# Attention heads paired across the halves of the array, another order in the out stage, and a last product on one engine

## What was changed

It acts in three places. In the attention, the steps of both key heads become one: `both_scores` and `both_pv` alternate between the halves of the array from matmul to matmul, and ScalarE copies v's transposes before the second recurrence tile's sigmoids. In the out stage, the sum of group C moves ahead of two early jobs, all `unit_low` of the first three units move behind group C's scaling, two later ones and two `unit_high` move by a job or more, and the squares of x are added two jobs late. At the end, VectorE alone multiplies by the last norm in parts of 3, 3 and 2 tiles (before: three pairs on VectorE and one on GpSimd), and the middle part is stored from ScalarE's queue.

```diff
+FIN_PARTS = (slice(0, 3), slice(3, 6), slice(6, 8))
...
-MIX_ORDER = ("k", "v", "q0", "gate0", "q1", "vt", "gate1", "s1", "s2", "q2", "q3", "t1", "t2", "lg0", "s3", "pv1", "s4",
-             "pv2", "lg1", "t3", "sc0", "s5", "t4", "su0", "pv3", "sb0", "pv4", "t5", "sc1", "pv5", "su1", "sumA", "sb1",
+MIX_ORDER = ("k", "v", "q0", "gate0", "q1", "vt", "gate1", "both_s1", "q2", "q3", "t1", "t2", "lg0", "both_s3", "both_pv1",
+             "lg1", "t3", "sc0", "s5", "t4", "su0", "both_pv3", "sb0", "t5", "sc1", "pv5", "su1", "sumA", "sb1",
              "sumB")
...
@@ sync
-            for m, ready, n in ((slice(0, 2), result_by_dve, 1), (slice(2, 4), result_by_dve, 2), (slice(6, KD), result_by_pool, 1), (slice(4, 6), result_by_dve, 3)):
-                sp.wait_ge(ready, n)
-                sp.dma_start(outs["y"][:, m, :], fin[:, m, :]).then_inc(stored, 16)
...
+            for i, m in enumerate(FIN_PARTS):
+                if i % 2 == 0:
+                    sp.wait_ge(result_ready, i + 1)
+                    sp.dma_start(outs["y"][:, m, :], fin[:, m, :]).then_inc(stored, 16)
...
@@ gpsimd
-            pool.wait_ge(fin_rstd, 1)
-            pool.wait_ge(fin_gained, KD)
-            nc.gpsimd.tensor_tensor(fin[:, 6:8, :], fin[:, 6:8, :], rstd_l[:, 0:YW].unsqueeze(1).broadcast_to([P, 2, YW]),
-                                    ALU.mult).then_inc(result_by_pool, 1)
@@ scalar
             q_evac(1)
+            v_tokens()
             sigmoids(1)
-            v_tokens()
...
             for m in range(KD):
-                if m == 3:
-                    for u in to_split(-1):
-                        unit_high(u)
+                for u in {4: to_split(-1)[:1], 5: to_split(-1)[1:]}.get(m, ()):
+                    unit_high(u)
...
+            for i, m in enumerate(FIN_PARTS):
+                if i % 2:
+                    act.wait_ge(result_ready, i + 1)
+                    act.dma_start(outs["y"][:, m, :], fin[:, m, :]).then_inc(stored, 16)
@@ vector
             split_heads("AB")
-            unit_low(to_split(-2)[0])
-            unit_low(to_split(-2)[1])
             scale_group("C")
             split_heads("C")
-            unit_low(to_split(-2)[2])
+            for u in to_split(-2)[:3]:
+                unit_low(u)
...
-                for u in {1: to_split(-2)[3:4], 2: to_split(-2)[4:5], 5: to_split(-1)[:1], 6: to_split(-1)[1:]}.get(m, ()):
+                for u in {3: to_split(-2)[3:4], 4: to_split(-2)[4:5], 5: to_split(-1)[:1], 6: to_split(-1)[1:]}.get(m, ()):
                     unit_low(u)
...
-                if m > 1:
-                    x2_add(m - 1)
+                if 2 < m < KD - 1:
+                    x2_add(m - 2)
+            for m in range(KD - 3, KD - 1):
+                x2_add(m)
...
-            for m in range(0, 6, 2):
-                V.tensor_tensor(fin[:, m:m + 2, :], fin[:, m:m + 2, :], rstd_l[:, 0:YW].unsqueeze(1).broadcast_to([P, 2, YW]),
-                                ALU.mult).then_inc(result_by_dve, 1)
+            for m in FIN_PARTS:
+                V.tensor_tensor(fin[:, m, :], fin[:, m, :], rstd_l[:, 0:YW].unsqueeze(1).broadcast_to([P, m.stop - m.start, YW]),
+                                ALU.mult).then_inc(result_ready, 1)
@@ tensor
+            def both_scores(t):
                 if t == 1:
                     pe.wait_ge(z_read["V"], read_count("k"))
                     pe.wait_ge(rstd_p_ready, 2)
-                elif t == 2:
                     pe.wait_ge(vt_read, 1)
                 else:
-                    pe.wait_ge(probs_t_ready, t - 2)
...
+                    pe.wait_ge(probs_t_ready, t - 1)
+                c = first_head(t) % HG
+                pe.wait_ge(z_read["A"], read_count(f"q{c + 1}"))
+                for i in range(2):
+                    for g in range(G):
+                        ins = mm(bank[ATT_BANK[t + g]][:, i * 2 * WIN:(i + 1) * 2 * WIN], q_sb[rows(g), c + i, BACK:BACK + OWN],
+                                 k_sb[rows(g), HALO:HALO + 2 * WIN], start=True, stop=True)
+                        if i:
+                            ins.then_inc(scores_done, 1)
...
+            def both_pv(t):
+                pe.wait_ge(probs_t_ready, t + 1)
+                if t == 1:
+                    pe.wait_ge(lx_read, 6)
+                c = first_head(t) % HG
+                for s in range(2):
+                    for g in range(G):
+                        ins = mm(bank[5][rows(g), c * OWN:(c + 2) * OWN], v_tok[:, s, rows(g)], probs_t[(t + g) % 2][:, s, :],
+                                 start=(s == 0), stop=(s == 1))
+                        if s:
+                            ins.then_inc(pv_done, 1)
...
-            for m in EARLY_OUT[:2]:
+            for m in EARLY_OUT[:1]:
                 out_job(m, early_ks)
             group_sum("C")
-            for m in EARLY_OUT[2:]:
+            for m in EARLY_OUT[1:]:
                 out_job(m, early_ks)
```

More of the change, by code:

```diff
@@ L266, in build @@
             "up_done", "up_second_half_copied", "up_halves_added", "up_begun", "up_read", "silu_done", "y_ready"))
-        down_done, fin_ready, fin_squared, fin_gained, fin_summed, fin_rstd, result_by_dve, result_by_pool = (sem(n) for n in (
-            "down_done", "fin_ready", "fin_squared", "fin_gained", "fin_summed", "fin_rstd", "result_by_dve", "result_by_pool"))
+        down_done, fin_ready, fin_squared, fin_gained, fin_summed, fin_rstd, result_ready = (sem(n) for n in (
+            "down_done", "fin_ready", "fin_squared", "fin_gained", "fin_summed", "fin_rstd", "result_ready"))
         high_ready, y_high, y_low, y_whole = (sem(n) for n in ("unit_high_ready", "y_high_ready", "y_low_ready", "y_bf16_ready"))
@@ L415, in _ @@
             sp.dma_start(outs["ffn_tail"], ffn_tail[:, :, :]).then_inc(stored, 16)
-            for m, ready, n in ((slice(0, 2), result_by_dve, 1), (slice(2, 4), result_by_dve, 2), (slice(6, KD), result_by_pool, 1), (slice(4, 6), result_by_dve, 3)):
-                sp.wait_ge(ready, n)
-                sp.dma_start(outs["y"][:, m, :], fin[:, m, :]).then_inc(stored, 16)
-            sp.wait_ge(stored, 16 * 12)
+            for i, m in enumerate(FIN_PARTS):
+                if i % 2 == 0:
+                    sp.wait_ge(result_ready, i + 1)
+                    sp.dma_start(outs["y"][:, m, :], fin[:, m, :]).then_inc(stored, 16)
+            sp.wait_ge(stored, 16 * (8 + len(FIN_PARTS)))
         @block.gpsimd
@@ L1232, in v_transposes @@
                 ins.then_inc(vt_done, 1)
-            def scores(t):
-                ps = bank[ATT_BANK[t]]
+            def both_scores(t):
                 if t == 1:
@@ L1238, in scores, with small_scores @@
                     pe.wait_ge(rstd_p_ready, 2)
-                elif t == 2:
                     pe.wait_ge(vt_read, 1)
                 else:
-                    pe.wait_ge(probs_t_ready, t - 2)
[L1243 to L1254, removed]
+                    pe.wait_ge(probs_t_ready, t - 1)
[7 more added lines that the diff above has]
+                            ins.then_inc(scores_done, 1)
+            def small_scores(t):
+                ps = bank[ATT_BANK[t]]
+                pe.wait_ge(probs_t_ready, t - 2)
+                pe.wait_ge(q_small_ready, 2 * G)
+                for lo, hi, keys, own in ((0, WIN, k_sb[:, HALO:HALO + WIN], place["ck"]), (WIN, WIN + HALO, k_sb[:, 0:HALO], k_sb[:, KV - 2:KV])):
+                    mm(ps[:, lo:hi], q_halo[:, :], keys, start=True, stop=False)
+                    ins = mm(ps[:, lo:hi], q_own[:, :], own, start=False, stop=True)
                 ins.then_inc(scores_done, 1)
@@ L1268, in transposes, with small_pv @@
                 ins.then_inc(trans_done, 1)
-            def pv(t):
+            def both_pv(t):
[9 more added lines that the diff above has]
+                            ins.then_inc(pv_done, 1)
+            def small_pv(t):
                 b = t % 2
                 pe.wait_ge(probs_t_ready, t)
[L1273 to L1286, removed]
+                ps = bank[ATT_BANK[t]]
+                p1, p2 = probs_t[b][:, 0, 0:P], probs_t[b][0:HALO, 0, P:2 * P]
+                for g in range(G):
+                    for first, n, o, keys, more in ((32 * g, HG * HALO, 256, v_tok[:, 0, :], v_halo), (64 + 32 * g, HG, 264, place["cv"], v_own)):
+                        mm(ps[rows(g), o:o + n], keys[:, rows(g)], p1[:, first:first + n], start=True, stop=False)
+                        ins = mm(ps[rows(g), o:o + n], more[:, rows(g)], p2[:, first:first + n], start=False, stop=True)
                 ins.then_inc(pv_done, 1)
@@ L1310, in _ @@
                 else:
-                    {"s": scores, "t": transposes, "pv": pv}[step[:-1]](int(step[-1]))
+                    {"both_s": both_scores, "s": small_scores, "t": transposes, "both_pv": both_pv, "pv": small_pv}[step[:-1]](int(step[-1]))
             def out_job(m, ks):
```

## What the kernel has to compute

```python
h = rmsnorm(x, g_mix)
z = h @ w_in
...
s = jnp.einsum('bnqkgd,bnskd->bnkgqs', qb, kk).astype(jnp.float32) * (HEAD_DIM ** -0.5)
...
p = sink_softmax(s, sink).astype(v.dtype)
o = jnp.einsum('bnkgqs,bnskd->bnqkgd', p, vv).reshape(B, T, D_ATTN)
...
merged = jnp.concatenate([
    rmsnorm(a_out, g_out[:D_ATTN]),
    rmsnorm(b_out, g_out[D_ATTN:D_ATTN + D_LRU]),
    rmsnorm(c_out, g_out[D_ATTN + D_LRU:])], axis=-1)
x = x + merged @ w_out
up = rmsnorm(x, g_ffn) @ w_up
upc, ffn_buf_new = causal_conv(ffn_buf, up, ffn_conv_w)
u, gt = jnp.split(upc, 2, axis=-1)
x = x + (jax.nn.silu(gt) * u) @ w_down
...
y_prompt = rmsnorm(xp, g_final)
```

## Baseline

| what | before |
|---|---|
| time, median of 3 runs | 237.89 us (236.71 to 253.25) |
| the profiled execution's own time | 237.04 us |
| its span on the slowest core | 235.2 us |
| busy: PE, DVE, ACT, POOL | 204.9, 187.0, 155.2, 66.7 us |
| chain that ended last, by engine | PE 37%, DVE 28%, ACT 17%, DMA 6%, issue 5% |

### One profiled run, no edit

One profiled execution on the slowest core, in us unless ns is written; L12 is line 12 of the kernel. 1 busy time (PEld: TensorE's weight loads), 2 busy tenths in 40 slices (PEclk: granted clock), 3 DMA queues, 4 the chain that ended last, 5 costly groups with the idle time before them and its releaser, 6 DMA issues.

```text
span 235.2 us, 4624 instructions; the slowest of 8 cores (232.4 to 235.2 us)
## 1 busy us (share of the span) xinstructions
PE 204.9 (87%) x1700; PEld 184.9 (79%) x1700; DVE 187.0 (79%) x365; ACT 155.2 (66%) x328; POOL 66.7 (28%) x98
## 2 busy tenths in 40 slices
PE   0969489999999999879699999999999855999980
PEld 0747469986596879779698999999999754999980
DVE  0769997694397888896788999999999995999912
ACT  4556381715897973557479788898888885776701
POOL 4544930000022000000003121222122126699942
PEclk9999999999999999999999999999999999799998
DMA  5999951999994643929939999999999964630002
GB/s 158 205 311 295 332 168 33 314 298 318 343 327 157 178 162 118 115 79 294 316 118 293 309 293 375 327 348 350 331 317 323 328 220 154 195 147 3 0 0 91
DMA packets 18325, 53.19 MB, mean 226 GB/s; under 512 B 3040, under 2 KB 5984, under 8 KB 18304
## 3 DMA queue, kind: packets, MB, share of 16 engines
q1 hardware_dynamic: 18160, 52.90, 71.7%
q10 hardware_dynamic: 144, 0.00, 0.0%
HBM read 52.13 MB, written 0.90 MB: 225 GB/s over the span
## 4 chain that ended last, share of the span: by engine, by line
PE 37%; DVE 28%; ACT 17%; DMA 6%; issue 5%; POOL 3%; SPq 2%; DVEq 0%; ACTq 0%; POOLq 0%
PE psum L1158 12%; DVE late_slots_low L1051 9%; PE psum L1410 9%; DMA xl<-in_xl 6%; DVE early_slots_low L1051 5%; ACT highs L687 5%; PE psum L1415 4%; DVE psum L1100 3%; DVE region_a L1109 2%; PE psum L1222 2%; DVE region_a L1116 2%; ACT region_a L782 2%; POOL sq_l L445 2%; PE psum L1171 2%; PE psum L1359 2%
## 5 line engine op out<-in xcount | busy, mean ns | idle before, releaser
L1051 DVE TENSOR_TENSOR late_slots_low<-late_slots,highs 128x1024 bf16<-128x1024 f32 (+1 forms) x35 | 42.3, 1226 | 0.0
L687 ACT ACTIVATE highs<-late_slots 128x1024 fp32r<-128x1024 f32 (+1 forms) x35 | 36.2, 1041 | 5.1 <-PE psum L1415 4.7
L1388 PE MATMUL psum<-h_high_low,highs 128*128 128x264 f32 x248 | 37.8, 294 | 1.0 <-DVE late_slots_low L1051 0.4
L1410 PE MATMUL psum<-y_high_low,highs 128*128 128x260 f32 x176 | 28.6, 303 | 5.7 <-DVE region_a L1116 3.3
L1388 PEld LDWEIGHTS psum<-h_high_low,highs 128*128 128x128 f32 x248 | 32.0, 188 | 1.8 <-issue 1.6
L492 POOL TENSOR_TENSOR region_a<-region_a 128x129 f32<-128x129 f32 x22 | 10.4, 475 | 76.0 <-ACT region_a L786 76.0
L1051 DVE TENSOR_TENSOR early_slots_low<-early_slots,highs 128x1024 bf16<-128x1024 f32 (+1 forms) x25 | 29.5, 1197 | 2.7 <-ACT highs L687 2.7
L1410 PEld LDWEIGHTS psum<-y_high_low,highs 128*128 128x128 f32 x176 | 23.8, 198 | 6.3 <-DVE region_a L1116 3.5
L687 ACT ACTIVATE highs<-early_slots 128x1024 fp32r<-128x1024 f32 (+1 forms) x25 | 25.4, 1033 | 1.1 <-PE psum L1415 1.1
L1158 PE MATMUL psum<-hl,late_slots 128*128 128x134 f32 x144 | 18.3, 279 | 0.0
L1158 PEld LDWEIGHTS psum<-hl,late_slots 128*128 128x128 f32 x144 | 17.2, 189 | 0.8 <-issue 0.8
(11 more groups left out here) (218 smaller groups left out, 440.7 us busy)
## 6 DMA issues: line engine op xcount, KB each, us to landing
late_slots<-in_w SPq DMA_DIRECT2D x40, 512.0 KB, 8.7
early_slots<-in_w SPq DMA_DIRECT2D x26, 512.0 KB, 9.0
late_slots<-in_w_down SPq DMA_DIRECT2D x9, 448.0 KB, 6.6
early_slots<-in_w_down SPq DMA_DIRECT2D x7, 448.0 KB, 7.6
region_a<-in_xp SPq DMA_DIRECT2D x7, 446.0 KB, 12.6
late_slots<-in_w_down SPq DMA_DIRECT2D x6, 512.0 KB, 6.8
early_slots<-in_w SPq DMA_DIRECT2D x4, 256.0 KB, 6.1
early_slots<-in_w_down SPq DMA_DIRECT2D x2, 512.0 KB, 8.0
```

What stands on the lines that cost most here:

```text
L687: nc.scalar.activation(high(u), slot(u)[:, 0:unit_len(u)], ACT.Copy).then_inc(high_ready, 1)
L1051: V.tensor_tensor(low(u), slot(u)[:, 0:unit_len(u)], high(u).bitcast(F32), ALU.subtract).then_inc(low_ready, 1)
L1388: mm(ps[:, 0:2 * SW], high(u)[:, k * P:(k + 1) * P], h2_hl[:, k, :, :].rearrange("p h t -> p (h t)"), start=(k == 0), stop=False)
L1410: mm(ps[:, 0:2 * YW], high(u)[:, (k - lo) * P:(k - lo + 1) * P], y_hl[:, k, :, :].rearrange("p h t -> p (h t)"), start=(k == 0), stop=False)
```

## A guess before measuring

TensorE carries most of the attention's chain of waits; VectorE and ScalarE pace the up stage, TensorE the down stage. Gains of 1.2 + 1.2 + 0.8 + 0.4 = 3.6 us take 237.9 to 234.3 us, range 231.4 to 237.7.

## Timing with the edit

Run time went down by 1.3%.

| | before | after |
|---|---|---|
| time, median | 238.15 us (four runs) | 234.62 us (233.88 to 234.98, four runs) |
| the profiled execution's own time | 237.04 us | 234.68 us |
| its span on the slowest core | 235.2 us | 232.9 us |
| busy: PE, DVE, ACT, POOL | 204.9, 187.0, 155.2, 66.7 us | 201.5, 186.7, 155.1, 64.0 us |

The ratio is 0.9866, with an interval of 0.983 to 0.9902: the change makes the kernel 1.3% faster.

What follows compares the result with a forecast made beforehand.

Steps and rivals of the forecast that it cites:

- Overlap of the halves: Attention: matmuls in opposite halves likely overlap, saving about 4 us of TensorE time, of which 1.2 us was counted.
- The wait for group C: Out stage: TensorE's 1.21 us wait for group C's scaling on VectorE goes away, worth about 1.2 us.
- VectorE behind the out stage: Out stage: VectorE's 1.90 us wait for ScalarE's square goes, but remainders delay sums; 0.8 us counted.
- The last stores: End: three stores on two queues, instead of four on one, let the last start about 0.4 us earlier.
- Through to the end: Up and down stages: neither waits for weights, so an earlier start should pass through to the end.

## Afterwards

### Why the prediction came near the time, and which of its steps failed

**The main cause.** The kernel became 1.3% faster because the attention and the out stage became 3.30 us shorter and the stages behind didn't give it back. The attention's part alone made the kernel 0.80% faster and shortened its stretch by 1.75 us, the out stage's part alone 0.59% and 1.55 us. The attention's gain comes from matmuls that lie in opposite halves of the array, next to each other in TensorE's order: a double step of scores takes 1.07 us in two halves and 1.99 us with both heads in one half, and with other work between the halves of the later steps 1.35 of the 1.75 us were lost again. The out stage's gain is, as the traces read, a wait of VectorE for ScalarE, 1.90 us, that is gone.

**Overlap of the halves, 1.2 us of about 4.** The prediction took the overlap as likely, and held that waits on VectorE and ScalarE would take most of it. Both held; the size was too small. TensorE saved 4.3 us: first scores from 2.34 to 1.06 us, the four steps in the middle from 4.13 to 2.08, the last two products from 2.02 to 1.02. At group A's sum 1.75 us of it had arrived, 0.55 more than counted. The rest went into gaps: TensorE's waits before the transposes, step 5's scores and step 5's transposes add up to 2.49 us after (0.56 + 0.60 + 1.07 + 0.26) and 0.50 us before. Counted from start to start, these four places became 2.50 us longer, nearly all of the 2.58 us that didn't arrive. What the prediction left out is that the first pair no longer waits for v's copies between its two halves. It held that the trace of before has no pair in opposite halves; the first two score steps were one, but the second began 1.28 us after the first, behind ScalarE's copies, too late to overlap. And VectorE's 70 to 90% busy, which it read, begins with the attention's second slice; the first shows 3 tenths.

The Trainium skill, in "TensorEngine Tiling (Array Packing)", "Key Properties", says that different tiles can load weights and multiply in parallel. This case's runs agree: 1.07 us for two halves against 1.99 us for the same work in one.

**The wait for group C, 1.2 us.** TensorE's wait of 1.21 us for VectorE's scaling of group C is gone, and the stretch from group A's sum to the first split out job became 1.06 us shorter, with the attention's change or without it. But this step failed as a gain of its own. VectorE adds up what TensorE's jobs give, and it waited for TensorE nowhere in the out stage, before or after. The prediction said itself that VectorE is the later one there, and still counted TensorE's wait in full beside VectorE's.

**VectorE behind the out stage, 0.8 us.** The wait of 1.90 us for ScalarE's square is gone, as the prediction said, and it accounts for the whole gain of the stage. From the remainders and the scaling of group C to its last square, VectorE has the same instructions before and after, and they took 15.84 us before and 14.06 after, 1.78 us less. They begin 0.24 us later after group A's sum, as the scaling now comes first. That leaves 1.54 us, where the two stretches of the stage gave 1.55 (1.06 + 0.49). So 0.8 us was too little for this wait and 1.2 us too much for the other, and that their sum of 2.0 us isn't far from 1.55 is luck. The price that the prediction named, three remainders in a row (3.49 us) ahead of the first sums and one of 1.22 us before the seventh, cost VectorE no time: it worked through them without a wait. Which move ended the wait is open. The change adds the squares later, and it also moves the rounding of two units, 1.99 us on ScalarE, that stood ahead of this square. All this is read from the traces; the moves in the out stage weren't tried one by one.

**The last stores, 0.4 us.** This step failed. The last store is indeed issued earlier, 1.74 us after the last products begin against 2.59, but a store issued earlier is not a store that has landed earlier. SyncE then waited 1.8 to 3.5 us for the landing after, 1.4 to 2.6 us before, and the stretch from the last products to the end was 5.41 us after against 4.53 before. Over more executions the difference goes under in the scatter: 4.04 to 5.41 us in four kernels with two queues, 4.53 to 5.21 us in three with the four stores of before. The end's part wasn't run alone, but the other two parts already make 1.39% where the whole change has 1.34%. With all three stores from SyncE the stretch was 4.02 us, and the issue of the last one came only 0.17 us later (1.91 us against 1.74). The Trainium skill, in "DMA: Bandwidth & Descriptors", "Issuing engines are not separate DMA queues", says that several issuing engines save only the time of issuing; the 0.17 us agree.

**Through to the end.** The prediction held that an earlier start of the up stage passes through. The stretch from the first split up unit to the last products took 108.25 us before and 108.32 after, and 108.30 to 108.36 in all the experiments.

The attention was counted at 1.2 us and gave 1.75, the out stage's two waits at 2.0 and gave 1.55, the stores at 0.4 and gave nothing that can be read. That the sum came near 3.6 us is in part luck: a term too small and two too large made up for one another.

### What to carry to other kernels

Matmuls that use only half of the array should stand next to a partner in the other half; the order within the group didn't matter here, but other work between them cost the whole overlap. When TensorE is made faster in a stage where other engines feed it, count the gain where the next stage begins, not in TensorE's busy time: of 4.3 us 1.75 arrived. Where two engines wait side by side in one stage, don't add their waits: follow the one that is later. For a store at the end, look at the landing, not at the issue, and compare several executions before a microsecond there is called a result.

### What the runs showed of the hardware that was not expected

Two matmuls in one half and then two in the other took 1.08 us, no more than in turns (1.07 us), where four in one half took 1.99 us; so a matmul of the second half didn't wait for both of the first, although it stands behind them.

The up and down stages together took 108.1 to 108.4 us on most cores and 109.7 to 109.9 on the others, before as after. The busy times by stretch of after show why, first on core 1, then on core 2 (stretch: us, busy us and count of PE, its weight loads, DVE, ACT and POOL, then TensorE's granted clock as a share, DMA share, GB/s):

```profile
184.00:188.00 4.00, 0.71 (x6) 0.66 (x6) 3.58 (x10) 3.96 (x11) 1.10 (x2) 1.00 0.94 312
...
192.00:196.00 4.00, 1.53 (x13) 1.06 (x12) 1.34 (x3) 2.00 (x4) 2.66 (x3) 0.98 0.38 135
196.00:200.00 4.00, 4.00 (x29) 3.86 (x27) 3.97 (x6) 3.31 (x4) 1.36 (x2) 0.60 0.53 162
...
184.00:188.00 4.00, 0.71 (x10) 0.53 (x9) 3.58 (x12) 4.00 (x12) 1.51 (x3) 0.89 0.95 287
188.00:192.00 4.00, 4.00 (x22) 3.90 (x23) 4.00 (x9) 3.03 (x9) 0.84 (x2) 0.50 0.17 65
192.00:196.00 4.00, 4.00 (x32) 3.65 (x31) 1.59 (x2) 1.46 (x3) 3.20 (x3) 0.76 0.74 202
```

Both cores' TensorE idled 3.29 us before the down stage. On core 2 the granted clock then fell to 0.50, the 1.2 GHz level, at once, while TensorE would have waited for products anyway. On core 1 it fell only in the stretch from 196 us (mean 0.60), after two more waits of 1.39 and 1.08 us, when the products were there and nothing hid it: its stretch took 109.69 us, core 2's 108.31. The other long cores of these two profiles, 0 of after and 0 and 7 of before, show the late fall too, and the other cores of after the early one.
